# Six slots for raw weight chunks and three for their split parts, in place of six slots in which the low part overwrites the raw chunk

**Profiler page.** One profiled execution on the slowest core, in us unless ns is written; L12 is line 12 of the kernel. 1 busy time (PEld: TensorE's weight loads), 2 busy tenths in 40 slices (PEclk: granted clock), 3 DMA queues, 4 the chain that ended last, 5 costly groups with the idle time before them and its releaser, 6 DMA issues.

```text
span 2421.3 us, 35272 instructions
## 1 busy us (share of the span) xinstructions
PE 2327.3 (96%) x13084; PEld 2000.9 (83%) x13084; DVE 1869.8 (77%) x2136; ACT 1419.0 (59%) x1428; POOL 66.3 (3%) x80
## 2 busy tenths in 40 slices
PE   9999999999999998989989979999999999999994
PEld 8877999897789998679978768888888888888883
DVE  5677898756779977665467668888888898988887
ACT  5565544456644336434335537777777777777773
POOL 0100000000000000000000010000000000000000
PEclk9999999999999999989999989999999999999997
DMA  6344555443464555168544249999999999999996
GB/s 260 129 157 174 209 192 182 166 156 132 160 230 176 191 184 193 65 214 262 181 166 157 96 153 406 370 391 372 389 373 388 375 387 376 385 377 384 379 378 262
DMA packets 94146, 615.89 MB, mean 254 GB/s; under 512 B 9808, under 2 KB 17632, under 8 KB 22496
## 3 DMA queue, kind: packets, MB, share of 16 engines
q1 hardware_dynamic: 88544, 591.51, 65.0%
q0 software_dynamic: 5504, 23.04, 2.5%
HBM read 599.30 MB, written 15.20 MB: 254 GB/s over the span
## 4 chain that ended last, share of the span: by engine, by line
PE 79%; issue 9%; DVE 6%; ACT 2%; DVEq 2%; POOL 1%; DMA 1%; ACTq 0%; POOLq 0%; SPq 0%
PE bank L320 24%; PE bank L322 24%; PE bank L321 24%; DVE w_lo L609 2%; DVEq L601 1%; PE bank L1828 1%; PE bank L391 1%; PE bank L468 1%; PE bank L438 1%; ACT w_hi L521 1%; PE bank L420 0%; PE bank L428 0%; DVE probs L668 0%; DMA raw<-in_weights_dram 0%; POOL probs L779 0%
## 5 line engine op out<-in xcount | busy, mean ns | idle before, releaser
L609 DVE TENSOR_TENSOR w_lo<-raw,w_hi 128x2048 fp32r<-128x2048 f32 x551 | 1251.1, 2295 | 270.9 <-ACT w_hi L521 248.1
L521 ACT CAST w_hi<-raw 128x2048 fp32r<-128x2048 f32 x552 | 1045.5, 1913 | 208.1 <-DMA raw<-in_weights_dram 198.8
L320 PE MATMUL bank<-w_hi,hT_hi 128*128 128x512 f32 (+3 forms) x1296 | 511.3, 395 | 1.7 <-DVEq L2522 1.7
L322 PE MATMUL bank<-w_hi,hT_lo 128*128 128x512 f32 (+3 forms) x1296 | 501.3, 387 | 0.0
L321 PE MATMUL bank<-w_lo,hT_hi 128*128 128x512 f32 (+3 forms) x1296 | 500.6, 386 | 0.0
L320 PE MATMUL bank<-hT_hi,w_hi 128*128 128x256 f32 x1536 | 441.6, 287 | 3.6 <-DVE x_tok L1453 1.9
L322 PE MATMUL bank<-hT_hi,w_lo 128*128 128x256 f32 x1536 | 437.1, 285 | 0.0
L321 PE MATMUL bank<-hT_lo,w_hi 128*128 128x256 f32 x1536 | 437.1, 285 | 0.0
L320 PE MATMUL bank<-w_hi,oT_hi 128*128 128x512 f32 x940 | 371.9, 396 | 5.3 <-DVEq L630 4.4
L321 PE MATMUL bank<-w_lo,oT_hi 128*128 128x512 f32 x940 | 367.5, 391 | 0.0
L322 PE MATMUL bank<-w_hi,oT_lo 128*128 128x512 f32 x940 | 367.4, 391 | 0.0
(11 more groups left out here) (286 smaller groups left out, 1588.0 us busy)
## 6 DMA issues: line engine op xcount, KB each, us to landing
raw<-in_weights_dram SPq DMA_DIRECT2D x554, 1024.0 KB, 4.9
token_rows<-all_cols SPq DMA_DIRECT2D x11, 512.0 KB, 9.6
arena<-in_norms_dram POOLq DMA_DIRECT2D x4, 1024.0 KB, 9.8
nat<-token_rows POOLq DMA_DIRECT2D x8, 512.0 KB, 7.8
unit_rows<-probs POOLq DMA_DIRECT2D x8, 512.0 KB, 6.9
arena<-in_b_gate_dram POOLq DMA_DIRECT2D x6, 512.0 KB, 4.0
unit_rows<-all_cols SPq DMA_DIRECT2D x4, 512.0 KB, 9.6
tables<-in_tables_b_dram POOLq DMA_DIRECT2D x1, 1216.0 KB, 5.5
```

The costliest lines, as they stand in the source:

```text
L320: mm(out, st[0], mv[0], start=start, stop=False, skip_group_check=True)
L322: return mm(out, st[1], mv[0], start=False, stop=stop, skip_group_check=True)
L521: self.isa.copy(m.w_hi[:, slot, :], m.raw[:, slot, :]).then_inc(m.hi_ready, 1)
L609: self.isa.tensor_tensor(m.w_lo[:, slot, :], m.raw[:, slot, :], m.w_hi[:, slot, :].bitcast(F32), ALU.subtract).then_inc(m.lo_ready, 1)
```

**Starting point.**

| what | value |
|---|---|
| time, median of 3 | 2423.32 us (2422.93 to 2425.72) |
| the profiled execution: its time, its span | 2422.93 us, 2421.3 us |
| mean granted TensorE clock | 0.976 |
| busy share of the span: TensorE matmuls, weight loads | 96%, 83% |
| VectorE, ScalarE, GpSimd | 77%, 59%, 3% |
| queue of the weight transfers, share of 16 DMA engines | 65.0% |
| HBM read | 599.30 MB, 254 GB/s over the span |

**Computes.**

```
def first_block(x, ...):
    for layer in range(DEPTH):                      # DEPTH = 2
        x = hybrid_layer(x, cos, sin, ...)          # rmsnorm, h @ w_in, three attentions, gates,
    return rmsnorm(x, norm_final)                   # w_branch, w_out; then h @ w_up, conv, silu, w_down

def second_block(x, ...):
    for l in range(DEPTH):
        mix = hybrid_mixer(x, pos, w_in[l], ..., w_out[l])
        x = layer_norm(DN_ALPHA * x + mix, ln1_w[l], ln1_b[l])
        if l % 2 == 0:
            f = swiglu(x, ffn_w_gate[l // 2], ffn_w_up[l // 2], ffn_w_down[l // 2])
        else:
            f = moe_swiglu(x, moe_router[l // 2], moe_w_gate[l // 2], moe_w_up[l // 2], moe_w_down[l // 2])
        x = layer_norm(DN_ALPHA * x + f, ln2_w[l], ln2_b[l])
    return x
```

**Modification.**

`raw` keeps its own memory with six slots, and `w_hi` and `w_lo` get three slots each, so the total stays at twelve slots of 8 KB a partition. The load of a chunk waits until the low part of the chunk six before is made, instead of until that chunk is used. The cast waits for the product of the chunk three before. `AHEAD` falls from 3 to 2, so that every `product_done` still names the same product, and the start of each layer splits one chunk less; four places are moved a little to suit.

```
--- before.py
+++ after.py
@@ -40,7 +40,8 @@
 N_EXP = 8
 CH = 2048
 RAW = 6
-AHEAD = 3
+SPLIT = 3
+AHEAD = 2
 NEG = -1e30
 SCALE = DH**-0.5
 FF_SUBS = D_FF // 256
@@ -125,7 +126,7 @@
 
 
         c, self.chunk = self.chunk, self.chunk + 1
-        return c % RAW, self.rings + c // RAW, self.rings * RAW + c
+        return c % RAW, c % SPLIT, self.rings + c // RAW, self.rings * RAW + c
 
 
 
@@ -167,10 +168,9 @@
         def sem(name):
             return ctx.enter_context(nc.semaphore(name))
 
-        with nc.sbuf_tensor("raw", [P, RAW, CH], F32) as raw:
-            self.raw = raw
-        self.w_lo = sb("w_lo", [P, RAW, CH], F32R)
-        self.w_hi = sb("w_hi", [P, RAW, CH], F32R)
+        self.raw = sb("raw", [P, RAW, CH])
+        self.w_hi = sb("w_hi", [P, SPLIT, CH], F32R)
+        self.w_lo = sb("w_lo", [P, SPLIT, CH], F32R)
         self.hT_hi = sb("hT_hi", [P, KT, S], F32R)
         self.hT_lo = sb("hT_lo", [P, KT, S], F32R)
         self.oT_hi = sb("oT_hi", [P, 12, S], F32R)
@@ -309,7 +309,7 @@
 
     def chunk(self):
 
-        slot, _, number = self.w.take()
+        _, slot, _, number = self.w.take()
         self.eng.wait_ge(self.m.lo_ready, number + 1)
         return self.m.w_hi[:, slot, :], self.m.w_lo[:, slot, :]
 
@@ -516,9 +516,10 @@
 
         m = self.m
         for _ in range(n):
-            slot, loads, _ = self.w.take()
-            self.eng.wait_ge(m.raw_full[slot], loads * 16)
-            self.isa.copy(m.w_hi[:, slot, :], m.raw[:, slot, :]).then_inc(m.hi_ready, 1)
+            raw, slot, loads, number = self.w.take()
+            self.eng.wait_ge(m.raw_full[raw], loads * 16)
+            self.eng.wait_ge(m.w_used, number + 1 - SPLIT)
+            self.isa.copy(m.w_hi[:, slot, :], m.raw[:, raw, :]).then_inc(m.hi_ready, 1)
 
     def squares(self, halves=(0, 1)):
 
@@ -604,9 +605,9 @@
 
         m = self.m
         for _ in range(n):
-            slot, _, number = self.w.take()
+            raw, slot, _, number = self.w.take()
             self.eng.wait_ge(m.hi_ready, number + 1)
-            self.isa.tensor_tensor(m.w_lo[:, slot, :], m.raw[:, slot, :], m.w_hi[:, slot, :].bitcast(F32),
+            self.isa.tensor_tensor(m.w_lo[:, slot, :], m.raw[:, raw, :], m.w_hi[:, slot, :].bitcast(F32),
                                    ALU.subtract).then_inc(m.lo_ready, 1)
 
     def low_half(self, half, banks, hi, lo, scales=None):
@@ -1074,7 +1075,8 @@
         self.squares((0,))
         self.turned_half(1, (2, 3), m.hT_hi, m.cols(layer, NORM_MIX + 4, 4))
         self.squares((1,))
-        self.split(7 if layer == 0 else 6)
+        self.split(4)
+        self.split(2)
         self.eng.wait_ge(m.rstd, w.next(m.rstd))
         self.inputs_out(STICK_IN[4])
         self.stick_beside_inputs(4)
@@ -1261,10 +1263,9 @@
         self.eng.wait_ge(m.shared_loaded, 16)
         self.eng.wait_ge(m.rstd, w.next(m.rstd))
         self.roots_out(0, cos, sin)
-        first = 1 if layer == 0 else 0
-        self.scaled_out(STICK_IN[0], 1 - first)
-        self.scaled_out(STICK_IN[1], -first)
-        self.split(1 + first)
+        self.scaled_out(STICK_IN[0], 1)
+        self.scaled_out(STICK_IN[1])
+        self.split(1)
         self.scaled_out(STICK_IN[2])
         self.split(1)
         self.scaled_out(STICK_IN[3])
@@ -2556,8 +2557,9 @@
             self.split(2)
             self.hidden_rows()
             self.gathered()
+            self.split(1)
             self.hidden_turned(LAST_HIDDEN)
-            self.split(4)
+            self.split(3)
         for t in range(TT):
             self.isa.tensor_scalar(m.x[:, t, :], m.x[:, t, :], ALPHA, None, ALU.mult)
         for t in range(TT):
@@ -2602,8 +2604,8 @@
             sp.dma_start(m.x[:], inp["x"][0].rearrange("(t p) d -> p t d", p=P)).then_inc(m.x_loaded, 16)
 
             def load(chunk):
-                raw, _, number = w.take()
-                sp.wait_ge(m.w_used, number + 1)
+                raw, _, _, number = w.take()
+                sp.wait_ge(m.lo_ready, number + 1)
                 sp.dma_start(m.raw[:, raw, :], inp["weights"][chunk]).then_inc(m.raw_full[raw], 16)
 
 
```

**Estimate beforehand.** TensorE was taken to bound the kernel nearly everywhere. 2423 + 14 (experts) + 6 (attention and gating) - 5 (earlier transfers) = 2438 us; likeliest 2434 us, as some stalls may fall into existing waits, range 2416 to 2468 us.

**Outcome.** The kernel now needs 0.93% more time.

| what | before | after |
|---|---|---|
| time, median of 6 runs each | 2424.92 us (2422.93 to 2437.62) | 2450.61 us (2449.26 to 2451.13) |
| ratio after to before | | 1.0093, 95% interval 1.0074 to 1.0111 |
| profiled execution: time, span | 2422.93, 2421.3 us | 2447.64, 2446.0 us |
| mean granted TensorE clock | 0.976 | 0.978 |

The kernel is slower by 0.93%, about 22.6 us of 2425, by the ratio; the two medians of the table lie 25.7 us apart. The two spans differ by 24.7 us; the following accounts for those.

What follows compares the result with a forecast made beforehand.

Steps and rivals of the forecast that it cites:

- TensorE bounds the kernel: Nearly everywhere, TensorE's share of the span is 96%; its idle time waits on LayerNorm adds, softmax and bank releases.
- the waits for transfers lie off the chain: ScalarE's 198.8 us of waiting for weight transfers lie off the chain that sets the end.
- Slower, with the likeliest time at 2434 us: Whole kernel: slower with chance 0.55, likeliest 2434 us, against faster 0.23 and same 0.22.
- The experts: Expert stage: a stall of 0.1 us in each of 56 steps and 1 us at each of 8 unit ends, 14 us.
- the loop: Experts: slot release, cast 1.91 us, subtraction 2.30 us, then use; 5.6 us available, about 0.1 to 0.2 us to spare.
- a ring of three slots: Split slots: TensorE frees one, ScalarE casts, VectorE subtracts, TensorE may use it; predicted as what is new.
- Both ScalarE's and VectorE's other work narrow the loop: Once a step, a Silu of 0.60 us and a copy delay the cast, a 0.69 us product the subtraction.
- The dense stages: Attention and gating, where VectorE's work is uneven: one chunk less lead gives a few waits, 6 us in all.
- The earlier transfers: Weight loads run further ahead as raw slots free sooner: at most 6.5 us returned, perhaps 5 us.
- a part of the stalls falls into waits that exist: Some new stalls may overlap existing waits, so the likeliest time was put at 2434 us instead of 2438 us.
- The rival: ScalarE and VectorE freer for LayerNorm and turned copies (24.2 us waited at one line), no new stall: about 2414 us; faster 0.23.

**Why the prediction was right on the direction, and which step had the wrong reason.**

The main cause of the slower time is the smaller lead in the fixed programs of ScalarE and VectorE: two chunks split ahead of what TensorE has used, at the places where they wait for it, instead of three. With that order alone, in the memory of before, with the loads of before and without the new wait of the cast, the kernel took 2453.53 us against 2425.65 before (ratio 1.0096, interval 1.0064 to 1.0128), as much as the whole change (1.0093, interval 1.0074 to 1.0111). With the lead of three put back in the experts alone, their loss was gone (2443.10 us in all; seven units in 831.1 us instead of 843.0, and 830.6 before the change). With the cast's wait alone, in the order of before and at a distance of four products, the kernel took 2430.40 us (ratio interval 0.9998 to 1.0037); at a distance of three products that wait was not run without the new order. Separate memory and earlier loads showed no effect: with both taken back the changed kernel took 2452.59 us, and with the loads alone held back as before 2452.17 us.

Point by point:

- **TensorE bounds the kernel, and the waits for transfers lie off the chain.** Right. The casts' 198.8 us of waiting for transfers all but vanished (5.6 us after), and the kernel was no faster.
- **Slower, with the likeliest time at 2434 us and 2416 to 2468 us as the range.** The measured 2450.61 us is slower and in the range, but the predicted rise of about 11 us is half of the measured 23 us by the ratio, and less than half of the 25.7 us between the medians.
- **The experts: 0.1 to 0.2 us to spare in a step, hence 0.1 us a step and 1 us a unit, 14 us.** Right in size. From the first unit's transposes on 13.4 us were lost, 1.76 us a unit over seven units, and with the matmuls of both traces side by side about 0.9 us of it comes at the turn of a unit and about 0.1 us in a step. The time that the loop takes is right as well: from the Silu that starts at the end of the product three before (1829.07) to the weight load of the down projection's first chunk (1834.62) it is 5.55 us, of the 5.6 us that two products last. A low part that was ready 2.6 us ahead of its weight load is now ready 0.06 us ahead. But a loop with time to spare causes no stall, and no row carried the 0.1 us and the 1 us; that they came out is in part luck.
- **The reason given for it: a ring of three slots, in which the cast has to wait for TensorE.** This step failed. I read the new wait as the cause and the new order as its form. The wait names the same product that the order already holds the cast behind: taking it away changed nothing (2452.59 with it, 2453.53 without, both in the memory and with the loads of before). What cost the time is the cast's place in the order. It now stands behind the Silu, which itself waits for TensorE's product of three chunks before, and behind the copy of the hidden rows, about 1.2 us together; it used to be done ahead of them. So it starts 4.3 us ahead of its product's first weight load instead of 6.8 us.
- **Both ScalarE's and VectorE's other work narrow the loop.** In the experts both are in the chain: the cast comes late, and VectorE, whose own product of 0.69 us and low parts of the hidden rows stand between the subtractions, passes the delay on to TensorE. But putting back ScalarE's lead alone was enough there: with three chunks on ScalarE and two on VectorE, seven units last 831.4 us. In the first two layers VectorE's place binds as well: in that run the stalls at 313 and 319 us stay, where a subtraction behind the convolution ends 0.15 us before TensorE starts its product.
- **The dense stages: a few waits, 6 us in all.** Too small. With only the experts' lead put back, the kernel is still slower by 0.63% (interval 0.41 to 0.86%), about 15 us, and by about 11 us against executions of the kernel before with a like granted clock (2443.10 us against 2430.70 to 2433.96 us, at 0.973 and 0.974). The two first layers cost 3.6 us each, by matmuls put side by side; the other parts are smaller steps in the mixers and the router, some of which go with the clock, and I haven't told those apart.
- **The earlier transfers give back 5 us, and a part of the stalls falls into waits that exist.** Not borne out. No gain shows from the first: the ratio to the kernel before is 1.0091 without the early loads (2452.17 us) and 1.0093 with them (2450.61 us), with intervals that would hide a few us, and seven units last 842.8 and 842.9 us. For the second I had taken off another 4 us without any row that carried it. Without these two the sum would have been 2443 us.

The rival, that ScalarE and VectorE would be freer and shorten TensorE's waits for the LayerNorm, didn't come about: that wait of the weight loads went from 24.2 to 25.7 us.

**What to carry to other kernels.**

Where engines run fixed programs, the number of buffers and the number of chunks prepared ahead of other work are two quantities. The slack is read, for each chunk, from the end of its preparation to the first weight load of its product (2.6 us before, 0.06 us after); where it is used up, the wait itself can follow some chunks later (two in a step here). An engine that waits 200 us for transfers has nothing to gain if that slack is already positive. When a change replaces a wait and moves the order with it, run the order alone before blaming the wait.

**What the runs showed of the hardware.**

- The clock of the first microseconds differs between kernels with the same matmuls there. The mean granted clock over the first 60 us was 0.97 in the kernel after and with the experts' lead put back, and 1.00 in the other profiled executions. In the kernel after it cost about 1.3 us: from 15.2 to 18.4 us of the span the matmuls came every 0.21 us instead of every 0.12 us. The Trainium skill (page "TensorE: Matmul & The Clock Gate", section "What's actually happening") says that the number of slow matmuls at the start varies from run to run; these traces agree as far as one profiled execution of each of several kernels can show it.
- The time of one kernel goes with its mean granted clock. Of 19 executions of the kernel before on one chip, those at 0.976 to 0.978 took 2419.52 to 2425.27 us, those at 0.973 and 0.974 took 2430.70 to 2433.96 us, and those at 0.970 and 0.971 took 2437.97 to 2441.77 us. A difference of 10 us between two kernels is read at a like clock.
- Transfers that run further ahead did no harm in the densest stage: from 1558 to 2402 us the kernel after kept the 16 DMA engines 98% busy at 375 GB/s (97% and 375 GB/s with the loads of before), and took the same time a unit (842.9 and 842.8 us for seven).
